# RWKV-7 recurrence: the last level of the blockwise inverse with only the blocks that are read

### Which function is being tuned?

```python
def step(S, inp):
    r_t, w_t, k_t, v_t, a_t, b_t = inp
    sa = jnp.einsum('bhij,bhj->bhi', S, a_t)
    S = (S * w_t[:, :, None, :] + sa[..., None] * b_t[:, :, None, :]
         + v_t[..., None] * k_t[:, :, None, :])
    y_t = jnp.einsum('bhij,bhj->bhi', S, r_t)
    return S, y_t
```

### What does the change do?

At the last level both products take only the blocks that are read. p is computed for the lower rows and the left columns of each head (32 columns of weights, 64 rows), z for the upper rows and the right columns (32 columns of weights, 32 rows). So no mask is needed: VectorE copies the lower left block of p to `a_c`, with one copy for each of the two heads. ScalarE copies f whole to `inv` (64 columns a head where it copied 32), and VectorE waits for that and then copies z's block over the upper right one, where it added z to f.

```diff
+        self.even_rows, self.odd_rows = ([slice(s * C + i * C // 2, s * C + (i + 1) * C // 2) for s in range(2)] for i in range(2))
+        self.sides = [slice(0, C // 2), slice(C // 2, C)]
...
+    def last_blocks(self, pe, key, lhs_t, rhs, odd):
+
+        bank = self.main.take(key)
+        pe.wait_ge(*self.main.free(key))
+        at, other = self.sides[odd], self.sides[1 - odd]
+        for j in range(KT):
+            for s, rows in enumerate(self.both):
+                inner = rows if odd else self.odd_rows[s]
+                done = pe.do.matmul(bank[(self.odd_rows if odd else self.even_rows)[s], j * C + other.start:j * C + other.stop],
+                                    lhs_t[inner, j, at], rhs[inner, j, other], start=True, stop=True, skip_group_check=True)
+        done.then_inc(*self.k.mm.mark(key))
...
-                self.product(pe, ("p", i, t, c), lv[c], self.fgv(c)[1])
+                if i + 1 < LEVELS:
+                    self.product(pe, ("p", i, t, c), lv[c], self.fgv(c)[1])
+                else:
+                    self.last_blocks(pe, ("p", i, t, c), lv[c], self.fgv(c)[1], 1)
...
-                self.product(pe, ("z", i, t, c), av[c], f)
                 if i + 1 < LEVELS:
+                    self.product(pe, ("z", i, t, c), av[c], f)
                     self.product(pe, ("zt", i, t, c), f, av[c])
+                else:
+                    self.last_blocks(pe, ("z", i, t, c), av[c], f, 0)
...
-                ve.do.tensor_tensor(tiles(self.a_c[c], C), tiles(self.main.view(key), C),
-                                    repeat(k.cst("levels", C, at=(i - 1) * C), KT), ALU.mult).then_inc(*self.main.mark(key))
+                if i + 1 < LEVELS:
+                    ve.do.tensor_tensor(tiles(self.a_c[c], C), tiles(self.main.view(key), C),
+                                        repeat(k.cst("levels", C, at=(i - 1) * C), KT), ALU.mult).then_inc(*self.main.mark(key))
+                    continue
+                for s, rows in enumerate(self.odd_rows):
+                    ve.do.tensor_copy(tiles(self.a_c[c], C)[rows, :, self.sides[0]],
+                                      tiles(self.main.view(key), C)[rows, :, self.sides[0]]).then_inc(
+                        *(self.main.mark(key) if s else v.mark(("a", t, c))))
...
-                    if t:
-                        ve.wait_ge(*k.mm(("u", t - 1, c)))
-                    for s, rows in enumerate(self.both):
-                        ve.do.tensor_tensor(self.inv_columns(c, s, 1), self.columns(f, i, 1)[rows], self.columns(z, i, 1)[rows],
-                                            ALU.add).then_inc(*(self.main.mark(("z", i, t, c)) if s else v.mark(("inv", t, c))))
+
+                    ve.wait_ge(*self.inv_s((t, c)))
+                    for s, rows in enumerate(self.even_rows):
+                        ve.do.tensor_copy(self.inv_heads(c, s)[0:C // 2, :, self.sides[1]], z[rows, :, self.sides[1]]).then_inc(
+                            *(self.main.mark(("z", i, t, c)) if s else v.mark(("inv", t, c))))
...
-                done = ac.do.copy(self.inv_columns(c, s, 0), self.columns(self.fgv(c)[0], LEVELS - 1, 0)[rows])
+                done = ac.do.copy(self.inv_heads(c, s), self.fgv(c)[0][rows])
```

More of the change, by code:

```diff
@@ L2520, in inverse_ve, with inv_heads @@
                     ve.wait_ge(*k.mm(("z", i, t, c)))
-                    if t:
-                        ve.wait_ge(*k.mm(("u", t - 1, c)))
-                    for s, rows in enumerate(self.both):
-                        ve.do.tensor_tensor(self.inv_columns(c, s, 1), self.columns(f, i, 1)[rows], self.columns(z, i, 1)[rows],
-                                            ALU.add).then_inc(*(self.main.mark(("z", i, t, c)) if s else v.mark(("inv", t, c))))
+                    ve.wait_ge(*self.inv_s((t, c)))
+                    for s, rows in enumerate(self.even_rows):
+                        ve.do.tensor_copy(self.inv_heads(c, s)[0:C // 2, :, self.sides[1]], z[rows, :, self.sides[1]]).then_inc(
+                            *(self.main.mark(("z", i, t, c)) if s else v.mark(("inv", t, c))))
                 pump()
-    def inv_columns(self, c, s, odd):
-        out = self.inv[self.both[c], :].rearrange("p (j s n) -> p s j n", s=2, n=C)[:, s]
-        return out[:, :, odd * C // 2:(odd + 1) * C // 2]
+    def inv_heads(self, c, s):
+        return self.inv[self.both[c], :].rearrange("p (j s n) -> p s j n", s=2, n=C)[:, s]
     def inverse_done(self, t, c):
```

### Where does the old version spend its time?

One profiled execution on the slowest core, in us unless ns is written; L12 is line 12 of the kernel. 1 busy time (PEld: TensorE's weight loads), 2 busy tenths in 40 slices (PEclk: granted clock), 3 DMA queues, 4 the chain that ended last, 5 costly groups with the idle time before them and its releaser, 6 DMA issues.

```text
span 3911.9 us, 58873 instructions
## 1 busy us (share of the span) xinstructions
PE 3525.2 (90%) x25622; PEld 2927.8 (75%) x25622; DVE 1663.2 (43%) x2587; ACT 1474.1 (38%) x2478; POOL 926.2 (24%) x424
## 2 busy tenths in 40 slices
PE   6998898999689999689999999999677879999997
PEld 5687777777488888567888888788566668888885
DVE  3624445552367777563111114411677551112125
ACT  4624344553454644334121122521566342212123
POOL 4220244344000000234222223421000433222222
PEclk9998899999799999899999999999888989999998
DMA  5110223453411110222111112323422322111112
GB/s 178 54 49 22 81 86 114 139 161 117 147 41 57 35 67 14 104 81 70 49 49 49 49 49 78 122 86 117 127 81 71 129 65 70 49 49 49 49 60 86
DMA packets 145825, 308.11 MB, mean 79 GB/s; under 512 B 14072, under 2 KB 71672, under 8 KB 144416
## 3 DMA queue, kind: packets, MB, share of 16 engines
q1 hardware_dynamic: 145568, 304.35, 24.3%
HBM read 253.93 MB, written 55.09 MB: 79 GB/s over the span
## 4 chain that ended last, share of the span: by engine, by line
PE 73%; DVE 15%; ACT 9%; issue 2%; POOL 1%; DMA 1%; SPq 0%; DVEq 0%; ACTq 0%
PE psum L480 60%; PE psum L2455 3%; DVE arena_float L3447 2%; DVE rena_float L523 1%; PE psum L2365 1%; PE psum L2572 1%; PE psum L3371 1%; ACT arena_float L2328 1%; PE psum L3350 1%; DVE tmp L2981 1%; ACT x_t L709 1%; DVE reset L523 1%; ACT arena_float L3399 1%; DVE arena_float L3464 1%; PE psum L2258 1%
## 5 line engine op out<-in xcount | busy, mean ns | idle before, releaser
L480 PE MATMUL psum<-arena_float32r,arena_float32r 128*128 128x512 f32 x11328 | 2633.6, 394 | 82.1 <-POOL arena_float32r L419 36.8
L480 PEld LDWEIGHTS psum<-arena_float32r,arena_float32r 128*128 128x128 f32 x11328 | 2147.7, 190 | 555.8 <-POOL arena_float32r L419 40.4
L419 POOL TENSOR_TENSOR arena_float32r<-rena_float,arena_float32r 128x1024 fp32r<-128x1024 f32 x340 | 831.5, 2449 | 1681.1 <-ACT arena_float32r L412 1680.8
L412 ACT CAST arena_float32r<-rena_float 128x1024 fp32r<-128x1024 f32 x340 | 354.8, 1047 | 575.3 <-DMA rena_float<-in_w_down 299.1
L2981 DVE TENSOR_TENSOR tmp<-tmp 128x512 f32<-128x512 f32 x128 | 104.6, 849 | 510.1 <-ACT tmp L2968 510.1
L2455 PE MATMUL psum<-rena_float,rena_float 64*64 64x64 f32 x7168 | 225.9, 220 | 24.0 <-DVE rena_float L2507 12.7
L2968 ACT ACTIVATE tmp<-psum 128x512 f32<-128x512 f32 x128 | 71.4, 597 | 465.8 <-PE psum L480 465.8
L2455 PEld LDWEIGHTS psum<-rena_float,rena_float 64*64 64x64 f32 x7168 | 216.6, 135 | 32.9 <-DVE rena_float L2507 15.1
L3029 DVE TENSOR_TENSOR x_t<-x_t,psum 128x1024 f32<-128x1024 f32 (+1 forms) x64 | 61.1, 954 | 389.4 <-PE psum L480 389.4
L2850 POOL TENSOR_TENSOR arena_float32r<-x_t,arena_float32r 128x512 fp32r<-128x512 f32 x8 | 12.6, 1572 | 661.8 <-ACT arena_float32r L2844 661.8
L1834 DVE SCALAR_TENSOR_TENSOR rena_float<-x_t,vec,rena_float 128x511 f32<-128x511 f32 (+1 forms) x96 | 99.2, 1048 | 92.9 <-ACT rena_float L1827 92.9
(11 more groups left out here) (343 smaller groups left out, 3234.7 us busy)
## 6 DMA issues: line engine op xcount, KB each, us to landing
rena_float<-in_w_up SPq DMA_DIRECT2D x80, 512.0 KB, 3.5
rena_float<-in_w_down SPq DMA_DIRECT2D x80, 512.0 KB, 3.5
rena_float<-in_w_in SPq DMA_DIRECT2D x32, 512.0 KB, 3.5
rena_float<-in_w_kv SPq DMA_DIRECT2D x24, 512.0 KB, 3.5
x_t<-in_x_t SPq DMA_DIRECT2D x32, 256.0 KB, 5.9
rena_float<-in_w_out SPq DMA_DIRECT2D x16, 512.0 KB, 3.4
rena_float<-in_w_ple_gate SPq DMA_DIRECT2D x16, 512.0 KB, 3.5
rena_float<-in_w_r SPq DMA_DIRECT2D x16, 512.0 KB, 4.0
```

The costliest lines, as they stand in the source:

```text
L412: ac.do.copy(self.split(i)[0], self.whole(i)).then_inc(*self.high.mark(i))
L419: po.do.tensor_tensor(low, self.whole(i), high, ALU.subtract).then_inc(*self.low.mark(i))
L480: done = pe.do.matmul(out[:, half(h if self.h is None else n % 2)], part[:, kk, cols], x[:, kk, half(h)], start=first, stop=kk == self.kt ...
```

### How long did it take before?

| | before |
|---|---|
| median of 3 runs | 3914.16 us (3913.95 to 3923.16) |
| profiled execution | 3913.66 us |
| its span | 3911.9 us |
| TensorE (PE) busy | 3525.2 us, 90% of the span |
| VectorE (DVE) busy | 1663.2 us, 43% |
| ScalarE (ACT) busy | 1474.1 us, 38% |
| matmuls of L2455 (products of the inverse) | 7168 in f32 with two f32 operands, 225.9 us busy, between 1083.7 and 1573.6 us of the span |

### Faster or slower?

About level: a run takes 0.29% more time than it did.

| | before | after |
|---|---|---|
| median of 7 runs each | 3916.49 us (3913.95 to 3927.31) | 3929.85 us (3925.52 to 3932.62) |
| span of the profiled execution | 3911.9 us | 3928.0 us |
| PE busy | 3525.2 us | 3531.8 us |
| DVE busy | 1663.2 us | 1664.3 us |
| ACT busy | 1474.1 us | 1477.3 us |

The time after is 1.0029 of the time before, with a 95% interval of 1.0018 to 1.0041: 0.3% slower. By this ratio that is 11.4 us; the two medians lie 13.4 us apart. Of the 16.1 us between the two spans, 2.4 us had arisen ahead of the first bonus product, in work that the change leaves alone; the other 13.7 us lie in the recurrence.

What follows compares the result with a forecast made beforehand. The prediction took VectorE, not TensorE, to set the order at the end of each tile's inverse. Shorter products (-2 us), VectorE's copies (+1.5) and TensorE's lower clock (+6.6) summed to +6 us, 3920 us, range 3911 to 3928 us.

Steps and rivals of the forecast that it cites:

- all three terms of the sum: In the recurrence: -2 us from shorter products, +1.5 us of VectorE work, +6.6 us from TensorE's lower clock; together +6 us.
- VectorE is the limit there: End of each tile's inverse: VectorE sets the order, so perhaps 2 us less TensorE work buys nothing in tiles 2 to 6.
- the clock would fall in tiles 2 to 6: Bonus product: TensorE waits 2.5 to 3 us and falls to the low clock, 1.3 us a tile, 6.6 us in all.
- The slower way that the prediction named: After the bonus product: low clock holds through the next 64 products in all seven tiles, about 13 us more, 3933 us.
- VectorE's extra work: Two maskings (1.28 us) become four copies of 1.4 to 1.7 us: about 0.3 us more in tiles 2 to 6, 1.5 us.
- The gain of 2 us in tiles 0, 1 and 7: Shorter products save 0.5 to 1 us each where VectorE has less to do or no bonus product follows, 2 us in all.
- ScalarE's doubled copies would be done in time: End of the inverse: ScalarE's doubled copies end before VectorE wants them; no term in the sum.

### Why was the prediction right, and which terms were too small?

The prediction was a slightly slower kernel, 3920 us with 3911 to 3928 us as range. The ratio of 1.0029 puts it at 3925.5 us on the 3914.16 us from which the prediction started, inside the range; the median of all runs afterwards, 3929.85 us against 3916.49 us for the kernel before, lies 2 us above it. The direction and the main cause were right. The size was about half (6 us forecast, 11 to 13 us measured), because all three terms of the sum erred the same way.

**The main cause is TensorE's clock.** For each token tile the inverse ends in a row of VectorE operations, and TensorE's next wide product, the bonus product (128x128 by 128x512), waits for the last of them. VectorE sets the pace there, so shorter products p and z of the last level don't bring that end nearer: TensorE does less in that time, and its clock falls from 2.4 to 1.2 GHz before the bonus product starts. With the change that product took 3.78 us where it had taken 1.98 us, and the 64 products behind it 2.28 to 2.40 us where they had taken 2.08 us, in each of tiles 2 to 6. With everything of the change left in and only three wide products a tile added to TensorE's waits, the clock stayed at the full level and four tiles (from the bonus product of tile 2 to that of tile 6) took 265.35 us, against 273.33 us with the change and 262.48 us before: the clock is 7.98 us of the 10.85 us, 2.0 us a tile.

**The second part is VectorE's copies.** Two maskings of 128x512 took 1.28 us, four copies of 32x256 took 1.79 us; the copies hold a quarter of the partitions and half the elements, but an operation of 256 elements took 0.42 us on 32, 64 and 128 partitions alike. With the clock held, replacing the copies by the old masking took four tiles from 265.35 to 261.88 us: 0.87 us a tile. Of this 0.51 us are the longer copies. The rest is about 0.1 us at each of three places: the copies and the two operations behind them start 0.03 or 0.04 us after the one ahead of them has ended, where the masking and the same two had started 0.08 or 0.09 us before that end. The Trainium skill, "VectorE: DVE Perf Modes", section "The TRN2 errata", says of operations that read SBUF that many small tiles each pay the memory latency that one large tile pays once. The copies here read PSUM, so no run here shows that for SBUF; what the runs show is of the same kind, 0.42 us for 256 elements and 0.69 us for 512.

**What the change was meant to save** is nearly nothing: with the clock held by the wide products and the old masking back, four tiles took 261.88 us against 262.48 us, 0.15 us a tile, and the times show no gain (ratio 0.9993, 0.9976 to 1.0010). A p or z product by itself went from 1.15 to 0.69 us, and that time became waiting.

Point by point:

- That VectorE is the limit there, so that less TensorE work buys nothing in tiles 2 to 6: right. TensorE's wait before the bonus product grew from 1.68 to 2.59 us; the prediction said 2.5 to 3 us.
- That the clock would fall in tiles 2 to 6, as it already did in tiles 0 and 1 after waits of 4.17 and 2.02 us: right in all five. Its price was put at 1.3 us a tile and measured 2.0 us. The step that mis-sized it took the price from tiles where the low clock had held for only part of the product (3.31 and 3.40 us, not 3.78 us; in tile 1 the clock fell 0.5 us after the product had begun), and it left out the products behind.
- The slower way that the prediction named, in which the low clock holds through the next 64 products too, with some 2 us more a tile and 3933 us in all, came in small part: these products took 0.2 to 0.3 us longer in tiles 2 to 6.
- VectorE's extra work was put at 0.3 us a tile and measured 0.87 us. The four copies were expected in 1.4 to 1.7 us and took 1.79 us, and the overlap with the operations around them, which was lost, was not in the sum.
- The gain of 2 us in tiles 0, 1 and 7 did not come. From tile 0's bonus product to tile 2's the kernel got 0.65 us slower. From tile 6's bonus product to the last VectorE operation of the recurrence it got 2.2 us slower, of which 2.0 us are that product and the 64 behind it, so tile 7 gained nothing either. There the first products of the chain, right behind z, took 3.53 us, 2.03 us before, while later ones that had run at the low clock before (1.98 and 1.63 us) took 1.15 and 1.10 us.
- That ScalarE's doubled copies would be done in time: right, they end over 3 us before VectorE needs them.

**What was wrong in the mechanism.** The prediction let the clock fall because TensorE waits longer ahead of the bonus product. The wait came out as forecast, but in the kernel after the clock had fallen by its start, or 0.2 us behind that in tile 2, so its length isn't what made the clock fall. The cause lies ahead of it, where this kernel has narrow products and a wait of 1.35 us between p and z. That all five tiles came out right is thus in part luck. The busy time of the profile didn't tell either: in the 3.84 us up to the fall TensorE was busy for 2.08 us, and before the change, in the 3.84 us up to the bonus product, for 2.08 us too, with whole products, and the clock stayed.

Narrow products in a row didn't keep the clock up. With the second chunk's z product made five times over, TensorE worked without a pause for 3.3 us, yet the granted clock fell after 1.1 us of it and was 0.50 behind; after a stop of 1.55 us the bonus product took 3.78 us, and the kernel took 3945.68 us. Products of 128x128 by 128x512 kept the clock at 1.00, but they filled the wait ahead of z too. So the narrow products make room for waiting, and as run here they didn't hold the clock either; that this comes from their width alone is not shown. The Trainium skill, "TensorE: Matmul & The Clock Gate", section "What's actually happening", says that the low clock is the default and that activity of the engine releases it; the runs agree in that added wide work kept the clock at 1.00.

Either half of the change is enough by itself, or nearly. With the old masking and narrow products the bonus product was slow in tiles 2 to 6 (3922.95 us in all, where the kernel before took 3917.33 us). With whole products and the new copies it was slow in four of the five (3928.07 us): the wait ahead of it was 2.11 us in each, and the clock fell when the product had begun, in tile 6 about 1 us after, and in tile 2 not at all. The kernel before, with a wait of 1.68 us, kept the full clock in all five. What decides between tiles of the same program stays open.

### To carry to other kernels

Before work is taken from TensorE, look whether it will do anything but wait in the time won, and what runs next: if a wide product follows, the lower clock can cost more than the work saved (here 2.0 us a tile for 0.15 us). Watch products that run at the full clock in some passes and at half in others; such a place is on the edge, and half a microsecond on another engine may tip it (here VectorE's copies alone, with 0.43 us more of waiting, did so in four tiles of five). And look up when the clock fell, not only what ran at the low one: the wait next to the slow product may have come after the fall. On VectorE, cutting one operation into parts by partitions saves nothing: four copies of 32x256 took 1.79 us, two operations of 128x512 1.28 us.

### What did the runs show of the hardware?

- The granted clock fell from 1.00 to 0.50 about 1.1 us after TensorE had begun 145 products of 32x32 back to back, and stayed there for the other 2.2 us of them; it was 1.00 over a stretch of 4.2 us of which two wide products took nearly half.
- In the kernel after, the clock fell 0.2 us after the last z product of tile 2, though no wait in the last level ahead of that had been over 1.35 us.
- A narrow f32 product of 32 columns with 32-column weights took 0.69 us for 32 recorded matmuls, where a 64-wide one by itself took 1.15 us: a quarter or an eighth of the arithmetic, three fifths of the time.
- An f32 operation of VectorE with 256 elements a partition took 0.42 us on 32, 64 and 128 partitions.
- The same wait of 2.11 us before the same product led to 1.98, 3.67, 3.52, 3.19 and 2.83 us in successive tiles.
- With five times as many narrow products in a row, TensorE stopped for 1.55 us among them with no release that the profile shows; this was not explained.
